# The causal mask of the prompt's attention: added on VectorE in PSUM in place of a bf16 matmul

## The chip, the cores and the metric

The kernel runs on one core of a Trainium2 chip, as one launch. Its time is the device time of that core in microseconds. The program is one inference step of a two-layer decoder trunk; the change touches one stage of the second layer.

## The reference, cut to what matters

The second layer's attention has three branches. For the prompt (512 positions, 16 query heads of 128 channels, 4 key/value heads) two of them come down to plain causal attention: the selected branch takes the 16 best of at most 8 blocks, so all, and the window of 512 positions spans the whole prompt. The third works on the means of 64-token blocks.

```python
def masked_softmax(s, mask):
    p = jax.nn.softmax(jnp.where(mask, s, NEG_INF), axis=-1)
    return p * mask
...
    s_s = jnp.einsum('btgrd,bgtmd->bgrtm', q, k_sel, preferred_element_type=jnp.float32) * scale
    p_s = masked_softmax(s_s, sel_ok)          # sel_ok: tok <= q_pos
    o_s = jnp.einsum('bgrtm,bgtmd->btgrd', p_s, v_sel)
...
    s_w = jnp.einsum('btgrd,blgd->bgrtl', q, kw, preferred_element_type=jnp.float32) * scale
    p_w = masked_softmax(s_w, w_ok)            # w_ok: 0 <= q_pos - w_pos < 512
    o_w = jnp.einsum('bgrtl,blgd->btgrd', p_w, vw)
    return gates[..., 0:1] * o_c + gates[..., 1:2] * o_s + gates[..., 2:3] * o_w
```

## The kernel before, in words

Each engine has its own instruction stream, written out by hand, and the streams meet in counting semaphores. The order of work on an engine is the order in its stream. Most of the program is projections by `main` (line 369), with the fp32 product made of three fp32r ones. The second layer then does the attention of the 8 sample rows and after it, in its own stage, the attention of the prompt; the output projection follows.

The prompt's stage loops over the 4 key/value groups. A group has 4 heads (e) by 2 branches (br) by 4 blocks of 128 queries (j): 32 units w, with e = w // 8, br = (w // 4) % 2, j = w % 4. A unit of block j has (j + 1) x 128 keys, so the blocks above the diagonal are never computed; only the last 128 columns, the diagonal block, need a mask. Scores go to `aux` (X), four PSUM banks used in turn; `main` (MP) holds the transposed probabilities and the outputs.

- PE, lines 1036 to 1126. `score(w)` multiplies queries by keys (line 1042), with `start=True, stop=False`, and then adds the mask to the diagonal block by a second matmul (line 1045) of a bf16 identity (`ident_bf`, IDB) and the bf16 mask (`causal_bf`, CAB: 0 on and below the diagonal, -1e30 above), which signals `s4_done`. In its turn w PE does `score(w + 3)`, the transposes of the probabilities of w (line 1108), and one piece of the value product (line 1084) of the last finished row of units; `finish` (line 1093) adds the compressed branch once in eight units. The scores of w wait for the exponential of w - 4, which reads the same bank; the transposes wait for `p4_scaled`.
- VectorE, lines 1915 to 1998. In turn w it does `max4(w + 2)`, the negated row maximum (line 1966), then the reciprocal of the row sum of w (line 1976) and the scaling of its probabilities by that and the gate (line 1977). Behind some units stand query scalings (line 1929), pieces of the compressed branch's softmax (lines 1937 to 1959), and the multiply of a finished head (lines 1995 and 1996). `seq5.do` issues an instruction and makes VectorE wait for its semaphore before it goes on; it stands where the next instruction reads the result. `seq5.loop` and the `assert` count such instructions for a turn of the loop.
- ScalarE, lines 1388 to 1409. In turn w it does the exponential of w + 2 (line 1394) and copies the transposed probabilities of w out of PSUM (line 1407).
- In front of the stage VectorE waits for three constants, makes the bf16 copies of the mask and the identity (lines 1917 and 1918), clears a tile (line 1920) and begins with the first queries; PE waits for both copies (line 1030).

Of the kernel before, what the change touches and what calls it, by code (L numbers as in the profile page):

```python
# [21 lines left out]
BF16 = mybir.dt.bfloat16  # L22
I32 = mybir.dt.int32
ALU = mybir.AluOpType
# [3 lines left out]
P = 128  # L28
# [3 lines left out]
NS = 8  # L32
# [87 lines left out]
def build(nc, I, O, xT_scr, x1_scr, szT_scr):  # L120
    ctx = ExitStack()
    with ctx:
# [4 lines left out]
        def at(name, off, shape, dt=F32):  # L127
            size = int(np.prod(shape[1:])) * (2 if dt == BF16 else 4)
            assert base + off + size <= LIMIT, (name, base + off + size, LIMIT)
            t_ = nc.alloc_sbuf_tensor_at(name, shape, dt, offset=base + off)  # L130
            return t_, off + (size + 31) // 32 * 32


        o = 0
        H_OFF = o
        HH, o = at("act_hi", o, [P, KT, T], F32R)
        HL, o = at("act_lo", o, [P, KT, T], F32R)
        WHL_OFF = o
        WH, o = at("w_hi", o, [P, 2, KT, P], F32R)
        WL, o = at("w_lo", o, [P, 2, KT, P], F32R)  # L140
        RAW_OFF = o
        RAW, o = at("w_raw", o, [P, 2, KT, P])
        A, o = at("act", o, [P, KT, T])
        ident, o = at("ident", o, [P, P])
        PTAB, _ = at("page_table", o, [1, P], I32)
        ones, o = at("ones", o, [P, P])
        g_even, o = at("gain_even", o, [P, KT])
        g_odd, o = at("gain_odd", o, [P, KT])
        eps_t, o = at("eps", o, [P, 1])
        mhalf, o = at("minus_half", o, [P, 8])  # L150
        BSUM_OFF = o
        BSUM, o = at("block_sum", o, [P, 2, 1024])
        ROW, o = at("block_row", o, [P, 2, 64], I32)
        ROW0, o = at("block_row0", o, [P, 64])
        TBI, o = at("table_rows", o, [P, 2], I32)
        TBF, o = at("table_rows_f", o, [P, 2])
        RS, o = at("rstd", o, [P, T])
        SSQ, o = at("row_sumsq", o, [P, 5, 2])
        RST, o = at("row_rstd", o, [P, 5])
# [3 lines left out]
        o = R_OFF  # L163
        VG, o = at("v_gain", o, [P, AH * P])
        BS, o = at("b_spatial", o, [P, AH * P])
        WST, o = at("w_spatial_t", o, [P, AH, P])
# [25 lines left out]
        o = E_OFF  # L192
# [102 lines left out]
        CMX, o = at("cmp_mx", o, [P, TT, REP])  # L295
        CSM, o = at("cmp_sm", o, [P, TT, REP])
        CAU, o = at("causal", o, [P, P])
        CAB, o = at("causal_bf", o, [P, P], BF16)
        IDB, o = at("ident_bf", o, [P, P], BF16)
        AMX, o = at("a_max", o, [P, 8])  # L300
        ASM, o = at("a_sum", o, [P, 8])
        AW, o = at("a_w", o, [P, 8])
# [8 lines left out]
        def sem(name):  # L311
            if name not in sems:
                sems[name] = ctx.enter_context(nc.semaphore(name))
            return sems[name]
# [7 lines left out]
        def wait(eng, s, v):  # L322

            eng.wait_ge(s, v)
            if not isinstance(v, int):
                eng.sem_inc(held, 1)
# [270 lines left out]
        def _(pe):  # L597
# [429 lines left out]


            pe.wait_ge(sem("os_done"), NS + 1)
            pe.wait_ge(sem("attn_ready"), 2)  # L1030
            pe.sem_inc(sem("p4_turned"), 4)
            pe.sem_inc(sem("pv4"), 2)
            pe.sem_inc(sem("o_done"), 1)
# [4 lines left out]
            with pe.Fori(0, KV) as i:  # L1038
                def score(w):
                    e, br, j = unit(w)  # L1040
                    wait(pe, sem("p4_exp"), 32 * i + w + 1)
                    nc.tensor.matmul(X[:, w % 4, 0:(j + 1) * P], QC[:, e, j * P:(j + 1) * P],  # L1042
                                     KTS[:, br, bass.ds(i, 1), 0:(j + 1) * P].rearrange("p a t -> p (a t)"),
                                     start=True, stop=False)
                    nc.tensor.matmul(X[:, w % 4, j * P:(j + 1) * P], IDB[:], CAB[:], start=False,  # L1045
                                     stop=True).then_inc(sem("s4_done"), 1)

                cmp_bank = MP[:, 1, 1, :]  # L1050

                def cmp_scores():
                    wait(pe, sem("group_static"), 2 * i + 2)
                    wait(pe, sem("qc_ready"), 4 * i + 4)
                    wait(pe, sem("o_used"), 4 * i + 2)
                    for e in range(REP):
                        ins = nc.tensor.matmul(MP[32 * e:32 * e + 32, 1, 1, :], KMG[:], QC[:, e, :], start=True,
                                               stop=True)
                    ins.then_inc(sem("c4_scored"), 1)

                def cmp_turn():
                    wait(pe, sem("c4_rows"), i + 1)
                    for j in range(TT):
                        ins = nc.tensor.transpose(cmp_bank[:, j * P:(j + 1) * P], CS[:, j * P:(j + 1) * P], ident[:])
                    ins.then_inc(sem("c4_turned"), 1)

                def cmp_turn_back():
                    wait(pe, sem("c4_probs"), i + 1)
                    for j in range(TT):
                        ins = nc.tensor.transpose(cmp_bank[:, j * P:(j + 1) * P],  # L1070
                                                  CPP[:, j].rearrange("p e n -> p (e n)"), ident[:])
                    ins.then_inc(sem("c4_back"), 1)

                def values(w, m):

                    e, br, j = unit(w)
                    o_ = MP[:, 1, e % 2, :]
                    if w == 3 and m == 0:
                        wait(pe, sem("vals_landed"), VALS_LANDED + 32 * i + 32)
                    if m == 0:  # L1080
                        if br == 0:
                            wait(pe, sem("o_used"), 4 * i + e + 1)
                        wait(pe, sem("pt4_evac"), 32 * i + w + 3)
                    ins = nc.tensor.matmul(o_[:, m * P:SEQ], VB[:, br, m, :], PT_[:, br, m, m * P:SEQ],  # L1084
                                           start=(br == 0 and m == 0), stop=False)
                    if m == TT - 1:
                        ins.then_inc(sem("pv4"), 1)

                def finish(e):

                    if e == 0:
                        wait(pe, sem("c4_probs_t"), i + 1)
                    nc.tensor.matmul(MP[:, 1, e % 2, :], VMG[32 * e:32 * e + 32, :], CPX[32 * e:32 * e + 32, :],
                                     start=False, stop=True).then_inc(sem("o_done"), 1)

                wait(pe, sem("qc_ready"), 4 * i + 1)
                for w in range(3):
                    score(w)
                for w in range(32):
                    e, br, j = unit(w)  # L1100
                    if w + 3 < 32:
                        if w + 3 == 8:
                            wait(pe, sem("qc_ready"), 4 * i + 4)
                        score(w + 3)
                    wait(pe, sem("p4_scaled"), 32 * i + w + 9)
                    wait(pe, sem("pt4_evac"), 32 * i + w + 1)
                    for m in range(j + 1):
                        ins = nc.tensor.transpose(MP[:, 0, w % 2, m * P:(m + 1) * P],  # L1108
                                                  PR[:, w % 4, m * P:(m + 1) * P], ident[:])
                    ins.then_inc(sem("p4_turned"), 1)  # L1110
                    if w % 8 == 4 and w >= 12:
                        finish(w // 8 - 1)
                    if w >= 4:
                        values(w // 4 * 4 - 1, w % 4)
                    if w == 3:
                        cmp_scores()
                    if w == 5:
                        cmp_turn()
                    if w == 10:
                        cmp_turn_back()  # L1120
                for m in range(TT):
                    values(31, m)
                finish(3)
# [331 lines left out]
        def _(dve):  # L1455
# [458 lines left out]

            dve.wait_ge(sem("os_done"), NS + 1)
            dve.wait_ge(sem("attn_consts"), 48)
            nc.vector.tensor_copy(CAB[:], CAU[:]).then_inc(sem("attn_ready"), 1)
            nc.vector.tensor_copy(IDB[:], ident[:]).then_inc(sem("attn_ready"), 1)
            seq5 = Seq(dve, "dve_step", SEQ4 + 5 * NS)
            seq5.do(nc.vector.memset(CPP[:], 0.0))  # L1920
            dve.sem_inc(sem("p4_scaled"), 8)
            dve.sem_inc(sem("o_used"), 2)
            with dve.Fori(0, KV) as i:
                seq5.loop(i, 7 + 31 + 4, SEQ4 + 5 * NS + 1)

                wait(dve, sem("pv4"), 8 * i + 2)

# [35 lines left out]
                def max4(w):  # L1963
                    j = w % 4
                    wait(dve, sem("s4_done"), 32 * i + w + 1)
                    nc.vector.tensor_reduce(AMX[:, w % 8:w % 8 + 1], X[:, w % 4, 0:(j + 1) * P], AX.X, ALU.max,  # L1966
                                            negate=True).then_inc(sem("max4"), 1)

# [2 lines left out]
                for w in range(32):  # L1971
# [19 lines left out]
                    for e2 in ([e - 1] if w % 8 == 5 and e >= 1 else []) + ([3] if w == 31 else []):  # L1991
# [3 lines left out]
                        seq5.do(nc.vector.tensor_tensor(a[:, SEQ:T], a[:, SEQ:T], SZH[:, e2 % 2, SEQ:T], ALU.mult))  # L1995
                        nc.vector.tensor_tensor(a[:, 0:SEQ], MP[:, 1, e2 % 2, :], SZH[:, e2 % 2, 0:SEQ],
                                                ALU.mult).then_inc(sem("o_used"), 1)
                assert seq5.n == 42, seq5.n


            dve.sem_inc(held, 1)
# [280 lines left out]
```

## Time and profile before

| | us |
|---|---|
| median of 3 runs (2250.96 to 2258.96) | 2257.95 |
| the profiled execution's own time | 2259.36 |
| its span | 2257.7 |
| the prompt's attention within the span (1765.0 to 2051.5) | 286.5 |
| PE busy, whole span | 2067.5 |
| VectorE (DVE) busy, whole span | 847.7 |
| ScalarE (ACT) busy, whole span | 628.7 |

How to read it: PE is the matmul, PEld its weight load. A row of the timeline has start, duration, engine, line and instruction; brackets tell how long the engine was idle before it and what ended that. Times are microseconds from the span's start. A matmul's duration holds the pipeline's depth, so neighbours overlap; the chain of waits shows what each adds to the path. "Granted clock" (PEclk) is the share of full speed that TensorE was given.

### The profile page before, as it was taken

What the parts mean: (1) busy time and instruction counts of PE and PEld (TensorE: products, weight loads), DVE (VectorE), ACT (ScalarE), POOL (GpSimd) and SP (SyncE); (2) the same over time, 40 slices, a digit from 0 to 9 for tenths busy, and PEclk for the clock granted to TensorE, in tenths of its full rate; (3) what the DMA queues carried; (4) which work ended last, traced back from release to release, by engine and by line L of the source; (5) the groups of instructions that cost most, each with busy time, mean ns of one, the idle gap of its engine ahead of it and who ended that gap; (6) DMA issues with size and microseconds to landing.
All of it is one profiled execution on the core that took longest, in us unless ns stands there. A gap on an engine that the chain in (4) does not pass through costs nothing.

```text
span 2257.7 us, 46585 instructions
## 1 busy us (share of the span) xinstructions
PE 2067.5 (92%) x16944; PEld 1881.1 (83%) x16944; DVE 847.7 (38%) x1243; ACT 628.7 (28%) x981; POOL 640.9 (28%) x711
## 2 busy tenths in 40 slices
PE   4999999999999999999999999977776788888999
PEld 4999999999999999999999999844544444547999
DVE  3453423436333533332333323232322455654221
ACT  5211111113222321211222222243342344544121
POOL 2444444354200356554555300022222000000000
PEclk7999999999999999999999999998898899999999
DMA  7789989888846486677232443488887100003452
GB/s 236 185 180 203 193 184 195 189 180 184 207 132 186 150 238 178 202 190 167 75 93 65 112 119 107 139 284 294 263 300 234 42 24 29 15 23 102 128 140 80
DMA packets 348671, 352.61 MB, mean 156 GB/s; under 512 B 15065, under 2 KB 286610, under 8 KB 347762
## 3 DMA queue, kind: packets, MB, share of 16 engines
q1 hardware_dynamic: 296914, 212.80, 32.5%
q0 software_dynamic: 38560, 128.54, 24.6%
q10 hardware_dynamic: 13072, 9.57, 1.4%
q8 instruction: 82, 1.34, 0.2%
q14 instruction: 43, 0.35, 0.1%
HBM read 327.31 MB, written 40.76 MB: 163 GB/s over the span
## 4 chain that ended last, share of the span: by engine, by line
PE 73%; DMA 11%; issue 7%; DVE 3%; POOL 3%; SPq 1%; ACT 1%; DVEq 1%; POOLq 0%; ACTq 0%
PE main L369 57%; DMA block_sum<-cache_cmp_kv,block_row 6%; PE aux L1042 3%; DMA sel_k_b<-cache_sel_kv 2%; PE aux L930 2%; PE main L1084 2%; PE main L1108 2%; DMA w_raw<-w_in_even 1%; PE main L981 1%; POOL block_sum L2093 1%; POOL v_norm L2120 1%; PE aux L768 1%; PE aux L942 1%; SPq L429 1%; DVE probs L1977 1%
## 5 line engine op out<-in xcount | busy, mean ns | idle before, releaser
L369 PE MATMUL main<-act_hi,w_hi 128*128 128x260 f32 x4128 | 843.7, 286 | 14.3 <-DVE act_lo L589 6.6
L369 PE MATMUL main<-act_hi,w_lo 128*128 128x260 f32 x4128 | 835.1, 284 | 0.0
L369 PE MATMUL main<-act_lo,w_hi 128*128 128x260 f32 x4128 | 833.3, 284 | 0.0
L369 PEld LDWEIGHTS main<-act_hi,w_hi 128*128 128x128 f32 x4128 | 639.9, 190 | 17.7 <-DVE w_lo L357 9.7
L369 PEld LDWEIGHTS main<-act_hi,w_lo 128*128 128x128 f32 x4128 | 639.3, 189 | 0.0
L369 PEld LDWEIGHTS main<-act_lo,w_hi 128*128 128x128 f32 x4128 | 638.3, 189 | 0.0
L357 DVE TENSOR_TENSOR w_lo<-w_raw,w_hi 128x2048 fp32r<-128x2048 f32 x129 | 295.2, 2288 | 155.1 <-ACT w_hi L352 144.8
L352 ACT CAST w_hi<-w_raw 128x2048 fp32r<-128x2048 f32 x129 | 245.9, 1906 | 261.6 <-PE main L369 214.5
L2093 POOL DMA_INDIRECT block_sum<-cache_cmp_kv,block_row x128 | 236.5, 1848 | 238.5 <-DMA block_sum<-cache_cmp_kv,block_row 224.6
L2220 POOL DMA_DIRECT2D sel_v<-cache_sel_kv x120 | 64.6, 539 | 394.6 <-issue 269.8
L1364 ACT COPY sel_k_t<-aux 128x512 f32<-128x512 f32 x160 | 89.7, 586 | 127.8 <-PE aux L930 127.1
L1042 PE MATMUL aux<-k_t,q_cmp 128*128 x256 | 99.5, 478 | 21.0 <-DVE q_cmp L1929 20.7
L1508 DVE TENSOR_TENSOR head_t<-main,rstd 128x520 f32<-128x520 f32 x40 | 28.0, 699 | 229.3 <-PE main L369 227.2
L2172 POOL TENSOR_TENSOR head_rows<-head_rows,qk_gain 128x640 f32<-128x640 f32 x28 | 89.6, 3202 | 30.2 <-DVE head_rows L1684 30.2
L1285 ACT ACTIVATE head_sq<-aux 128x640 f32<-128x640 f32 x28 | 19.7, 705 | 268.2 <-PE aux L768 268.2
L1084 PE MATMUL main<-probs_t,v_static 128*128 128x512 f32 (+3 forms) x256 | 90.7, 444 | 2.5 <-ACT probs_t L1407 2.5
L1108 PEld LDWEIGHTS main<-ident,probs 128*128 128x128 f32 x320 | 34.6, 140 | 68.6 <-issue 67.0
L1394 ACT ACTIVATE probs<-aux,a_max 128x128 f32<-128x128 f32 (+3 forms) x128 | 67.7, 529 | 83.1 <-DVE a_max L1966 82.5
L1042 PEld LDWEIGHTS aux<-k_t,q_cmp 128*128 128x128 f32 x256 | 47.6, 209 | 49.0 <-issue 42.3
L1108 PE MATMUL main<-ident,probs 128*128 128x128 f32 x320 | 58.8, 282 | 27.3 <-DVE probs L1977 23.8
L1407 ACT COPY probs_t<-main 128x128 f32<-128x128 f32 (+3 forms) x128 | 54.5, 426 | 98.6 <-PE main L1108 98.6
L1966 DVE TENSOR_REDUCE a_max<-aux 128x1 f32<-128x128 f32 (+3 forms) x128 | 62.7, 490 | 48.2 <-PE aux L1045 45.9
(295 smaller groups left out, 1688.1 us busy)
## 6 DMA issues: line engine op xcount, KB each, us to landing
w_raw<-w_in_odd SPq DMA_DIRECT2D x56, 1024.0 KB, 5.7
w_raw<-w_in_even SPq DMA_DIRECT2D x39, 1024.0 KB, 5.9
sel_v<-cache_sel_kv POOLq DMA_DIRECT2D x120, 256.0 KB, 3.8
w_raw<-w_out_even SPq DMA_DIRECT2D x16, 1024.0 KB, 7.4
sel_k_a<-cache_sel_kv SPq DMA_DIRECT2D x64, 256.0 KB, 5.4
sel_k_b<-cache_sel_kv SPq DMA_DIRECT2D x64, 256.0 KB, 5.1
w_raw<-w_out_odd SPq DMA_DIRECT2D x16, 1024.0 KB, 6.7
win_kv_sample_out<-state_win_kv SPq DMA_DIRECT2D x8, 2044.0 KB, 11.8
```

What stands on the lines that cost most here:

```text
L352: nc.scalar.copy(WH[:, slot], RAW[:, slot]).then_inc(w_hi, 1)
L357: nc.vector.tensor_tensor(WL[:, slot], RAW[:, slot], WH[:, slot].bitcast(F32), ALU.subtract).then_inc(w_split, 1)
L369: ins = nc.tensor.matmul(MP[:, slot, b, 0:HALF], w_[:, slot, k, :], x_[:, k, b * HALF:(b + 1) * HALF], start=(k == 0 and q == 0), stop=(k ...
L1042: nc.tensor.matmul(X[:, w % 4, 0:(j + 1) * P], QC[:, e, j * P:(j + 1) * P], KTS[:, br, bass.ds(i, 1), 0:(j + 1) * P].rearrange("p a t -> p ...
L1084: ins = nc.tensor.matmul(o_[:, m * P:SEQ], VB[:, br, m, :], PT_[:, br, m, m * P:SEQ], start=(br == 0 and m == 0), stop=False)
L1108: ins = nc.tensor.transpose(MP[:, 0, w % 2, m * P:(m + 1) * P], PR[:, w % 4, m * P:(m + 1) * P], ident[:])
L1364: nc.scalar.copy(SKT[:, b % 2, :, (t_ % 4) * P:(t_ % 4 + 1) * P], X[:, t_ % 2, :].rearrange("p (g t) -> p g t", g=KV)).then_inc(sem("k_eva ...
L1394: nc.scalar.activation(PR[:, w % 4, 0:(j + 1) * P], X[:, w % 4, 0:(j + 1) * P], ACT.Exp, bias=AMX[:, w % 8:w % 8 + 1], accum_out=ASM[:, w ...
L1966: nc.vector.tensor_reduce(AMX[:, w % 8:w % 8 + 1], X[:, w % 4, 0:(j + 1) * P], AX.X, ALU.max, negate=True).then_inc(sem("max4"), 1)
L2093: nc.gpsimd.indirect_dma_start(out=BSUM[:, r], out_offset=None, in_=cmp_rows, in_offset=bass.IndirectOffsetOnAxis(ap=ROW[:, r, n:n + 1], a ...
L2172: pseq2.do(nc.gpsimd.tensor_tensor(kn, kn, GQ[:, gain].unsqueeze(1).to_broadcast([P, 5, P]), ALU.mult))
L2220: nc.gpsimd.dma_start(SV[:, j], page[:, 512:1024]).then_inc(sem("vals_landed"), 16)
```

## The change

The mask is no longer added by PE. The score product becomes a matmul of its own (`start=True, stop=True`) and signals `s4_done`. VectorE adds the fp32 mask (`causal`, CAU) to the diagonal block in PSUM, in place, waits for that add, and takes the maximum as before. The bf16 copies, their buffers and PE's wait for them go; VectorE's own step count grows by 32 for a group.

```diff
-        CAB, o = at("causal_bf", o, [P, P], BF16)
-        IDB, o = at("ident_bf", o, [P, P], BF16)
@@ PE, in front of the stage
             pe.wait_ge(sem("os_done"), NS + 1)
-            pe.wait_ge(sem("attn_ready"), 2)
@@ PE, score(w)
                     nc.tensor.matmul(X[:, w % 4, 0:(j + 1) * P], QC[:, e, j * P:(j + 1) * P],
                                      KTS[:, br, bass.ds(i, 1), 0:(j + 1) * P].rearrange("p a t -> p (a t)"),
-                                     start=True, stop=False)
-                    nc.tensor.matmul(X[:, w % 4, j * P:(j + 1) * P], IDB[:], CAB[:], start=False,
-                                     stop=True).then_inc(sem("s4_done"), 1)
+                                     start=True, stop=True).then_inc(sem("s4_done"), 1)
@@ VectorE, in front of the stage
             dve.wait_ge(sem("attn_consts"), 48)
-            nc.vector.tensor_copy(CAB[:], CAU[:]).then_inc(sem("attn_ready"), 1)
-            nc.vector.tensor_copy(IDB[:], ident[:]).then_inc(sem("attn_ready"), 1)
@@
-                seq5.loop(i, 7 + 31 + 4, SEQ4 + 5 * NS + 1)
+                seq5.loop(i, 7 + 31 + 4 + 32, SEQ4 + 5 * NS + 1)
@@ VectorE, max4(w)
                     wait(dve, sem("s4_done"), 32 * i + w + 1)
+                    diag = X[:, w % 4, j * P:(j + 1) * P]
+                    seq5.do(nc.vector.tensor_tensor(diag, diag, CAU[:], ALU.add))
                     nc.vector.tensor_reduce(AMX[:, w % 8:w % 8 + 1], X[:, w % 4, 0:(j + 1) * P], AX.X, ALU.max,
                                             negate=True).then_inc(sem("max4"), 1)
@@
-                assert seq5.n == 42, seq5.n
+                assert seq5.n == 74, seq5.n
```

## Rows read from the trace of the kernel before

**Rows 1.** The page: PE's busy time, and the chain that ended last by engine.
```profile
PE 2067.5 (92%) x16944; PEld 1881.1 (83%) x16944; DVE 847.7 (38%) x1243; ACT 628.7 (28%) x981; POOL 640.9 (28%) x711
...
PE 73%; DMA 11%; issue 7%; DVE 3%; POOL 3%; SPq 1%; ACT 1%; DVEq 1%; POOLq 0%; ACTq 0%
```

**Rows 2.** Stretches, one per key/value group: length, busy time by engine, clock, DMA.
```profile
1765.00:1838.60 73.60, 59.53 (x264) 34.10 (x264) 40.75 (x121) 31.98 (x97) 3.94 (x8) 0.94 0.11 33
1838.60:1910.79 72.19, 59.34 (x264) 34.05 (x264) 39.88 (x118) 31.98 (x97) 1.92 (x4) 0.95 0.08 24
1910.79:1982.90 72.11, 59.18 (x264) 33.95 (x264) 39.92 (x119) 31.97 (x97) 1.92 (x4) 0.97 0.08 21
1982.90:2051.50 68.60, 60.20 (x264) 34.35 (x264) 39.13 (x116) 31.98 (x97) 0.00 (x0) 0.95 0.18 52
```

**Rows 3.** Waits in the second group: total us, times, longest us.
```profile
DVE a_max L1966 <- PE aux L1045: 11.3, 18, 1.6
...
PE main L1108 <- DVE probs L1977: 6.0, 12, 1.3
```

**Rows 4.** Timeline of VectorE and PE, units 20, 21, 24, 26, 28.
```profile
1882.58 1.12 PE L1093 MATMUL main<-cmp_probs_t,v_mean_static 32*128 32x512 f32 x2
...
1883.65 0.41 DVE L1977 TENSOR_SCALAR probs<-probs,a_w,gate_rows 128x256 f32<-128x256 f32 x1 [0.24 <-DVE a_w L1976]
...
1884.87 0.39 PE L1108 MATMUL main<-ident,probs 128*128 128x128 f32 x2
...
1889.26 0.35 DVE L1977 TENSOR_SCALAR probs<-probs,a_w,gate_rows 128x128 f32<-128x128 f32 x1 [0.24 <-DVE a_w L1976]
...
1889.90 0.30 PE L1108 MATMUL main<-ident,probs 128*128 128x128 f32 x1
...
1892.19 0.48 DVE L1977 TENSOR_SCALAR probs<-probs,a_w,gate_rows 128x384 f32<-128x384 f32 x1 [0.24 <-DVE a_w L1976]
...
1893.13 0.50 PE L1108 MATMUL main<-ident,probs 128*128 128x128 f32 x3
...
1895.79 0.34 DVE L1977 TENSOR_SCALAR probs<-probs,a_w,gate_rows 128x128 f32<-128x128 f32 x1 [0.24 <-DVE a_w L1976]
...
1896.63 0.28 PE L1108 MATMUL main<-ident,probs 128*128 128x128 f32 x1
...
1896.84 1.12 PE L1093 MATMUL main<-cmp_probs_t,v_mean_static 32*128 32x512 f32 x2
```

**Rows 5.** Groups by form, second group: busy us, mean ns, idle before.
```profile
L1045 PE MATMUL aux<-causal_bf,ident_bf 128*128 128x128 bf16 x32 | 7.3, 228 | 0.0
```

**Rows 6.** Chain of waits: start us, us on the chain, what.
```profile
1880.63 0.06 PE aux L1045
...
2052.93 1.91 ACT w_hi L352
```

**Rows 7.** Timeline at the stage's head.
```profile
1764.99 0.23 DVE L1917 CAST causal_bf<-causal 128x128 bf16<-128x128 f32 x1 [2.97 <-DMA causal<-consts]
...
1765.41 0.48 DVE L1920 MEMSET cmp_probs<- 128x512 f32 x1
```

**Rows 8.** Timeline of VectorE: neighbours without and with a wait.
```profile
1853.36 0.41 DVE L1977 TENSOR_SCALAR probs<-probs,a_w,gate_rows 128x256 f32<-128x256 f32 x1 [0.24 <-DVE a_w L1976]
1853.69 0.28 DVE L1966 TENSOR_REDUCE a_max<-aux 128x1 f32<-128x128 f32 x1
...
1857.45 0.29 DVE L1942 TENSOR_TENSOR cmp_x<-main,cmp_bias 128x128 f32<-128x128 f32 x1
1857.89 0.29 DVE L1943 TENSOR_REDUCE cmp_mx<-cmp_x 128x16 f32<-128x128 f32 x1 [0.15 <-DVE cmp_x L1942]
```

**Rows 9.** VectorE's waits, 1838.6 to 1868.7, the group's first 16 maxima.
```profile
DVE a_max L1966 <- PE aux L1045: 5.6, 6, 1.6
```

**Rows 10.** Stretches, columns as in rows 2: PE busy, granted clock.
```profile
1640.00:1650.00 10.00, 7.02 (x52) 3.87 (x50) 1.38 (x2) 5.90 (x12) 2.38 (x4) 1.00 0.99 355
...
1840.00:1842.00 2.00, 2.00 (x7) 1.34 (x7) 0.60 (x2) 0.46 (x2) 0.00 (x0) 0.50 0.00 0
```

## The prediction

> **What bounds the kernel now.** I read the page first. PE is busy for 92% of the span, and 73% of the chain that ended last lies on it [rows 1]. That is an average: most of it is the projections, which this change leaves alone. So I cut out the stage that it touches, the prompt's attention, with the view by stretches: four key/value groups that take 73.6, 72.2, 72.1 and 68.6 us [rows 2]. In them PE is busy for 59 to 60 us and VectorE for 39 to 41, so some 12 us of each group are waits on PE even where it is the busiest engine. The waits of one group show where: PE's transposes wait 12 times, 6.0 us, for VectorE's scaled probabilities, and VectorE's maximum waits 18 times, 11.3 us, for PE's scores [rows 3]. Each is late for the other: the stage is bound by a loop through both, with neither saturated. The timeline shows how tight it is. Number the 32 units (head, branch, 128 queries) of a group 0 to 31. In its turn w PE does the scores of w+3, the transposes of w and a piece of the value product; VectorE does the maximum of w+2, then reciprocal and scaling of w. In turn 24 the scaling ends at 1889.26 + 0.35 = 1889.61 and the transposes start at 1889.90, so the hand-over is 0.29 us. In unit 26 it is 1893.13 - 1892.67 = 0.46, in 28 it is 0.50, in 21 it is 0.81 [rows 4]. What lies above 0.29 is slack: 0, 0.17, 0.21 and 0.52 us. So PE starts nearly every unit's transposes as soon as VectorE lets it. The same stretch gives the pace: the product of line 1093 comes at 1882.58 and at 1896.84, 14.26 us for eight units [rows 4], 1.78 for one.
>
> **What is removed.** Of each of the 128 units one bf16 matmul of 128 columns and its weight load. The view by form gives it 228 ns of busy time and 7.3 us for a group [rows 5], but most of that is the pipeline's depth, under its neighbours: the chain of waits charges it 0.06 us where it is on the path [rows 6]. VectorE's maximum can also start 0.06 earlier, since the score product itself now signals. I take 0.06 x 128 = 7.7 us as the most it gives back, and in the loop only where PE's leg counts. The two casts at the stage's head go as well: from the first cast to the memset behind them is 1765.41 - 1764.99 = 0.42 us [rows 7], once, and directly on the path to the first query scaling. The wait for the mask's transfer stays in front of them.
>
> **What is added.** Of each unit one fp32 add of 128x128 by VectorE, from PSUM and SBUF into PSUM, and behind it a wait for VectorE's own semaphore, before the maximum may read it. No add into PSUM is in the trace. Line 1942 is nearest: same shape, same sources, into SBUF, with the same wait behind it. It takes 0.29 us, and the instruction that waits for it starts at 1857.89, 0.44 after it [rows 8]. I take 0.44 per unit. Queued behind the wait on VectorE are this unit's maximum, then the reciprocal and scaling of the unit two places older. ScalarE's exponential waits for the first and PE's transposes for the last. The pure throughput would still fit: per unit VectorE issues a maximum, a reciprocal and a scaling in about 1.2 us out of 1.78, and 0.44 more makes 1.6. It is the loop that does not fit.
>
> By the trace an op that waits costs more than one that doesn't: the maximum at 1853.69 starts 0.33 after the scaling at 1853.36, which itself takes 0.41, so unheld neighbours overlap by 0.08, while behind line 1942 there is a gap of 0.15 [rows 8]. The Trainium skill (VectorE: DVE Perf Modes, The DRAIN you can't avoid) says that the semaphore costs nothing extra and that only the number of ops counts. By that rule the wait is free and an added op is its duration less the overlap; the trace speaks against it, and I keep 0.44. What the free wait would make is the second rival.
>
> **The sum, by delays.** Let D(w) be by how much PE's transposes of unit w come later than before. VectorE's maximum of w+2 needs the scores of w+2, which PE gives just after turn w-2, so they are late by D(w-2) - 0.06; the add makes that + 0.44; the scaling of w follows on the same engine, and then the transposes. So D(w) = D(w-2) + 0.38 less the slack of unit w. Through units 22, 24, 26, 28 that gives 4 x 0.38 - 0 (22, read the same way, has none) - 0 - 0.17 - 0.21 = 1.14 us in eight units. The odd units gain 1.52 - 0.52 = 1.00 and are pulled along. I take 1.1 per eight units. This holds where VectorE waits for PE before the maximum.
>
> In a group's first 16 units it mostly doesn't: besides the units it has the other three query scalings, two copies and the softmax of the compressed branch. Of the 16 maxima in 1838.6 to 1868.7 only 6 waited for PE [rows 9]; 10 followed on VectorE's own work without idle time. There the add is paid in full: 10 x 0.44 = 4.4 us. The first unit of a group has nothing ahead of it and pays 0.38 through score, add, maximum, exponential. At the other waits I take the slack to absorb it. The last 16 units pay 2 x 1.1 = 2.2.
>
> A group: 0.4 + 4.4 + 2.2 = 7.0 us. Four groups: 28. Less 0.4 for the casts: 27.6. Nothing behind the stage hides it: in the chain, ScalarE's split of the output projection's first weights stands at 2052.93, right behind VectorE's last multiply of the last group, and waits for no transfer [rows 6]. The profiled execution took 2259.4 us (span 2257.7), and would take 2287; the median of the runs shown is 1.4 below it, so I forecast **2285 us**, 1.2% more.
>
> **Bounds.** Below: if only the 0.06 counted and every add fell into idle time, -7.7 us; if the mask matmul's whole busy time lay on the path, 7.3 x 4 = -29 us. Above: if no wait absorbed anything and the wait cost the 0.24 us that stands behind the reciprocal, in brackets [rows 4], (0.29 + 0.24 - 0.06) x 128 = +60 us. Between these 0.44 with the slacks read off is nearest to rows of the same kind. The forecast's own range, with the add at 0.38 to 0.55, is +18 to +40 us: 2276 to 2298.
>
> **Rivals.**
> 1. *PE is the bound, VectorE's idle time takes the add* (the other side). In 72 us VectorE idles for over 30, and PE, with one weight load and one matmul less per unit, sets a shorter pace. Gain 7.7 us: 2250; with the whole busy time of line 1045 2229. It decides if the handed-over slack is over 0.38 us in most units. For it: 11.3 us of waits for PE [rows 3] against 14.1 us of adds. Against it: of the four slacks read, one is over 0.38. Chance 0.12 (0.07 by more than 0.5%).
> 2. *The wait is free.* Then the add costs 0.29 - 0.08 = 0.21, and a step of the loop 0.15: 10 x 0.21 + 0.15 + 2 x (4 x 0.15 - 0.38) = 2.7 us a group, +10.3 in all: 2268. This is the page's rule told above; the gap behind line 1942 speaks against it, but an add into PSUM may be cheaper than one into SBUF. Chance 0.15, half of it within 0.5%.
> 3. *Nothing is absorbed.* Every unit pays 0.38 or more: 49 to 60 us, 2307 to 2318. It needs a gap as behind the reciprocal and slacks that vanish once ScalarE is late as well. Chance 0.06.
> 4. *PE's clock falls.* At a group's head, after PE's idle, its granted clock is 0.50, one of its two levels [rows 10], 1.2 GHz, and the first scores run at that rate. With more waits PE would be busy for some 57 of 79 us. If that brought the low level to the first 12 units, where a PE leg is some 1.5 us, it would cost about 12 x 1.0 us a group, +48 on top: 2333. Against: 7.0 busy us in 10 stood at a clock of 1.00 [rows 10], about the same share. The skill (TensorE: Matmul & The Clock Gate, HAM oscillation — how this bites in real kernels) warns that waits inside a matmul stream bring back the low rate; the row has waits and the full rate. Chance 0.03.
>
> **Chances.** Forecast 0.64, rivals 0.12, 0.15, 0.06, 0.03. Half a per cent, 11 us, is about what a measurement of this kernel tells from no change. Faster 0.07; same 0.05 + 0.07 = 0.12; slower 0.64 + 0.08 + 0.06 + 0.03 = 0.81. The range 2263 to 2303 leaves out rival 1, the parts of 3 and 4 beyond, and little else: 0.20.
>
> **What would show it.** A group takes 78 to 80 us instead of 72. The add's row has about 290 ns, and the maximum starts 0.44 after it. VectorE's waits for PE before the add fall from 11.3 us to about half; PE's transposes wait for the scaling two or three times as long as 6.0. Eight late units take 15.4 us instead of 14.26, and most of the loss stands in the first half of each group. PE's clock stays. Everything in front of and behind the stage is as before. The forecast is wrong if the add with its wait takes 0.3 or less, or if the late units' pace stays at 14.3.

## The result: 1.4% slower, and the profile after

The changed kernel takes 2284.28 us (median of 4 runs, 2280.74 to 2286.74), the kernel before 2256.65 beside it; the ratio is 1.0138, 95% interval 1.0113 to 1.0164. The forecast was 2285 and slower. Nearly all of it lies in the prompt's attention. I measure that stage from the first query scaling to the start of the last head's multiply on VectorE: 1766.56 to 2052.00 before, 285.4 us, and 1760.12 to 2073.72 after, 313.6 us. That is +28.2; the forecast's sum for it was 28. The profiled spans differ by 21.4 us only, because the stage began 6.4 us earlier in the changed kernel's profiled execution; over all fourteen profiled executions of this document that start lies anywhere between 1755.7 and 1770.1. The medians are 27.6 us apart.

The page of the changed kernel, its first line and the chain by engine. PE's share of the chain went from 73 to 69%, VectorE's from 3 to 5 [rows 1]:

```profile
PE 2064.7 (91%) x16816; PEld 1871.7 (82%) x16816; DVE 881.3 (39%) x1369; ACT 630.5 (28%) x981; POOL 644.4 (28%) x711
...
PE 69%; DMA 11%; issue 8%; DVE 5%; POOL 3%; SPq 1%; ACT 1%; DVEq 1%; POOLq 0%; ACTq 0%
```

Its four groups by stretches (columns as in [rows 2]). From query scaling to query scaling each is 6.8 to 7.7 us longer (the first stretch of [rows 2] began 1.6 us earlier, with the casts). VectorE is busy some 8 to 9 us more, PE for about the same time. The mean clock is 0.93 to 0.94 in place of 0.94 to 0.97; the part on the clock below shows where that comes from:

```profile
1760.12:1839.03 78.91, 59.49 (x232) 32.21 (x232) 48.56 (x150) 32.70 (x97) 1.94 (x4) 0.93 0.09 26
1839.03:1917.97 78.94, 59.22 (x232) 32.41 (x232) 48.56 (x150) 32.61 (x97) 1.92 (x4) 0.93 0.07 21
1917.97:1997.73 79.76, 60.25 (x232) 32.72 (x232) 48.57 (x150) 32.43 (x97) 1.92 (x4) 0.93 0.07 20
1997.73:2073.72 75.99, 59.77 (x232) 32.44 (x232) 47.87 (x149) 32.53 (x97) 0.00 (x0) 0.94 0.17 47
```

Its waits in the second group. Against [rows 3] the larger wait is now the other one: PE's transposes wait 13.7 us in place of 6.0, VectorE 6.6 in place of 11.3:

```profile
PE main L1103 <- DVE probs L1972: 13.7, 18, 1.9
...
DVE aux L1960 <- PE aux L1039: 6.6, 11, 1.5
```

Its timeline on the two engines in that group (L1960 the add, L1961 the maximum, L1972 the scaling, L1103 the transposes, L1991 the head's multiply, which comes once in eight units). The maximum starts 0.44 us after the add. The transposes of unit 21 start 1890.39 - 1890.08 = 0.31 after the scaling ended, those of unit 26 0.33 and of unit 28 0.30, so the slacks of [rows 4] are gone. Eight units in the middle of the group (between the first, second and third multiply) take 15.77 and 16.17 us, where the multiplies before the change stand 14.29 and 14.33 apart:

```profile
1874.57 0.69 DVE L1991 TENSOR_TENSOR act<-main,sz_head 128x512 f32 x1 [0.41 <-DVE act L1990]
...
1889.67 0.41 DVE L1972 TENSOR_SCALAR probs<-probs,a_w,gate_rows 128x256 f32<-128x256 f32 x1 [0.24 <-DVE a_w L1971]
1890.34 0.69 DVE L1991 TENSOR_TENSOR act<-main,sz_head 128x512 f32 x1
1890.39 0.41 PE L1103 MATMUL main<-ident,probs 128*128 128x128 f32 x2
1890.94 0.29 DVE L1960 TENSOR_TENSOR aux<-aux,causal 128x128 f32<-128x128 f32 x1
1891.38 0.29 DVE L1961 TENSOR_REDUCE a_max<-aux 128x1 f32<-128x128 f32 x1
...
1899.47 0.48 DVE L1972 TENSOR_SCALAR probs<-probs,a_w,gate_rows 128x384 f32<-128x384 f32 x1 [0.24 <-DVE a_w L1971]
1900.28 0.52 PE L1103 MATMUL main<-ident,probs 128*128 128x128 f32 x3
...
1903.39 0.34 DVE L1972 TENSOR_SCALAR probs<-probs,a_w,gate_rows 128x128 f32<-128x128 f32 x1 [0.24 <-DVE a_w L1971]
1904.03 0.30 PE L1103 MATMUL main<-ident,probs 128*128 128x128 f32 x1
...
1906.51 0.69 DVE L1991 TENSOR_TENSOR act<-main,sz_head 128x512 f32 x1
```

### The profile page after: what moved, and what is told of

Its sections match the earlier page's. It is cut to its first block, busy times and chain, and to the rows that moved or that the text cites. A ratio compares the mean times of both kernels' runs of the same rounds, so it can differ in the third digit from the quotient of the medians.

```text
span 2279.1 us, 46711 instructions
## 1 busy us (share of the span) xinstructions
PE 2064.7 (91%) x16816; PEld 1871.7 (82%) x16816; DVE 881.3 (39%) x1369; ACT 630.5 (28%) x981; POOL 644.4 (28%) x711
## 4 chain that ended last, share of the span: by engine, by line
PE 69%; DMA 11%; issue 8%; DVE 5%; POOL 3%; SPq 1%; ACT 1%; DVEq 1%; POOLq 0%; ACTq 0%
PE main L367 56%; DMA block_sum<-cache_cmp_kv,block_row 7%; PE aux L928 2%; DMA sel_k_b<-cache_sel_kv 2%; PE aux L1039 2%; DMA w_raw<-w_in_even 1%; PE main L979 1%; PE main L1103 1%; PE main L1079 1%; DVE probs L1972 1%; DVE aux L1960 1%; PE aux L940 1%; POOL v_norm L2115 1%; DMA win_v<-win_kv_sample_out 1%; PE aux L766 1%
## 5 line engine op out<-in xcount | busy, mean ns | idle before, releaser
L1103 PEld LDWEIGHTS main<-ident,probs 128*128 128x128 f32 x320 | 36.6, 146 | 116.2 <-issue 115.3
L1103 PE MATMUL main<-ident,probs 128*128 128x128 f32 x320 | 61.9, 294 | 55.5 <-DVE probs L1972 54.9
```

## The experiments

All in one table first; the stage is measured as above, in one profiled execution of each kernel; the ratio is that of the whole time to the kernel before on the same chip. The stage is the finer measure: whole times of the kernel before scatter by 7 to 17 us on one chip. Of its own scatter the first three groups of one kernel tell, which do the same work: they differ by 0.1 to 1.9 us.

| kernel | stage us | against before | ratio, 95% interval |
|---|---|---|---|
| before | 285.4 | | |
| the change | 313.6 | +28.2 | 1.0138 (1.0113 to 1.0164) |
| e1: no mask at all | 283.2 | -2.3 | 1.0003 (0.9986 to 1.0020) |
| e2: matmul and add | 317.4 | +32.0 | 1.0145 (1.0108 to 1.0182) |
| e3: spare op, waited for | 316.2 | +30.8 | 1.0139 (1.0098 to 1.0181) |
| e4: spare op, no wait | 299.8 | +14.4 | 1.0051 (1.0033 to 1.0070) |
| e5: two adds | 351.5 | +66.0 | 1.0302 (1.0264 to 1.0339) |
| e6: change, one wait | 287.9 | +2.4 | 1.0022 (1.0004 to 1.0041) |
| e7: before, reordered | 277.2 | -8.3 | 0.9981 (0.9965 to 0.9998) |
| e8: add in units 0 to 15 | 301.9 | +16.5 | one run, 1.0025 |
| e9: add in units 16 to 31 | 296.8 | +11.3 | one run, 1.0034 |
| e10: two mask matmuls | 292.1 | +6.7 | one run, 1.0022 |
| e11: before, reciprocal first | 265.2 | -20.2 | 0.9903 (0.9875 to 0.9930) |
| e12: change, reciprocal first | 284.5 | -0.9 | 1.0004 (0.9988 to 1.0021) |

**Is it the add, or the matmul that went?** e1 takes the matmul out and puts nothing in its place, so it leaves out the causal mask of the diagonal blocks; e2 puts the add in and keeps the matmul. Here and below the step counts of `seq5.loop` and the `assert` follow the edit and are not shown.

```diff
@@ e1, score(w)
-                                     start=True, stop=False)
-                    nc.tensor.matmul(X[:, w % 4, j * P:(j + 1) * P], IDB[:], CAB[:], start=False,
-                                     stop=True).then_inc(sem("s4_done"), 1)
+                                     start=True, stop=True).then_inc(sem("s4_done"), 1)
@@ e2, max4(w)
+                    diag = X[:, w % 4, j * P:(j + 1) * P]
+                    seq5.do(nc.vector.tensor_tensor(diag, diag, CAU[:], ALU.add))
```

> The kernel before with the mask matmul taken out and nothing in its place: these scores stay unmasked (left out: the causal mask of the diagonal blocks). Theory (the loop through VectorE and PE sets the pace): PE's leg is 0.06 us shorter per unit, and only that comes back; a step of two units falls by 0.06, less where VectorE is the late one: about 1 us a group, 72.2 to 71.2, in all -4 us (a ratio of 0.998). Rival (PE is the bound): the whole 0.06 x 128 = 7.7 us, up to 29 us if the row's full 228 ns is on the path, so 70.3 to 64.9 us a group.

> The kernel before with VectorE's add and its wait put in as well, the mask matmul kept (the mask is added twice, so masked scores are -2e30 and the output is the same). Theory: the add alone makes the loss, and the matmul's 0.06 us only adds to PE's leg: 31 us over the kernel before (27.6 of the change plus the 4 of the first run), 80 us a group. Rival (the loss has to do with the matmul gone: another accumulation form, a changed hand-over of scores to VectorE): with the matmul kept, the time is near that of before, under +10 us.

Without the mask the stage is 2.3 us shorter and the whole time the same. That rules out that PE's matmul is what the stage pays for. With both it is 32.0 us longer, more than with the change. The loss comes from putting the add in, not from taking the matmul out.

**Is it the write into PSUM, the op or its wait?** e3 puts a spare op with the add's shape and sources in the add's place, e4 the same without the wait.

```diff
@@ e3, max4(w); JK is a spare SBUF tile of four slots
+                    seq5.do(nc.vector.tensor_tensor(JK[:, w % 4], X[:, w % 4, j * P:(j + 1) * P], CAU[:], ALU.add))
@@ e4
+                    nc.vector.tensor_tensor(JK[:, w % 4], X[:, w % 4, j * P:(j + 1) * P], CAU[:], ALU.add)
```

> The kernel before with one more VectorE op per unit at the place of the add: the same shape and sources (PSUM scores plus mask), but written to a spare SBUF tile that nobody reads, and with VectorE's own wait behind it. Mask matmul kept. Theory (0.29 us plus 0.15 of gap in VectorE's part of the loop, whatever it computes): +31 us as with both, 80 us a group. Rival (writing PSUM in place, or the bank shared with PE, is what costs): less than half of that, under +15 us.

> As the third run, but nothing waits for the spare op. Theory (a held successor costs the gap and the lost overlap, 0.44 against 0.21 us per op): 0.15 to 0.21 us per step, 3 to 3.5 us a group, +13 us in all. Rival (the wait is free, only the count of ops matters, as the Trainium skill has it in VectorE: DVE Perf Modes, The DRAIN you can't avoid): the same as the third run.

An op that changes nothing costs 30.8 us when it is waited for. Its match is e2, which also keeps the matmul and costs 32.0, so the write into PSUM and what is computed matter by some 1 us at most. Without the wait it costs 14.4. The timeline of VectorE in e3 (L1967 the spare op, L1968 the maximum), 0.43 from start to start (0.42 to 0.44 in all 128):

```profile
1897.10 0.28 DVE L1967 TENSOR_TENSOR spare<-aux,causal 128x128 f32<-128x128 f32 x1
1897.53 0.29 DVE L1968 TENSOR_REDUCE a_max<-aux 128x1 f32<-128x128 f32 x1
```

and in e4, 0.21 (0.20 or 0.21 in all 128):

```profile
1882.82 0.29 DVE L1967 TENSOR_TENSOR spare<-aux,causal 128x128 f32<-128x128 f32 x1
1883.03 0.28 DVE L1968 TENSOR_REDUCE a_max<-aux 128x1 f32<-128x128 f32 x1
```

So more than half of the price is the wait. The Trainium skill (VectorE: DVE Perf Modes, The DRAIN you can't avoid) reports that eight copies with a semaphore after each took as long as eight with one at the end, so that the semaphore cost nothing extra there. These two kernels, which differ only in the wait, say 0.22 us per op and 16.4 us in the stage; for these short ops the measurement decides against it.

**Does it go on in proportion?** e5 does the changed kernel's add twice.

```diff
                     seq5.do(nc.vector.tensor_tensor(diag, diag, CAU[:], ALU.add))
+                    seq5.do(nc.vector.tensor_tensor(diag, diag, CAU[:], ALU.add))
```

> The changed kernel with the add and its wait done twice per unit (the mask is added twice, the output is the same). Theory: 0.44 us more in VectorE's part. The slack is used up by the first add, and VectorE's own work of a unit becomes 1.2 + 0.88 = 2.1 us, longer than PE's 1.8: nearly every unit pays in full, about +10 us a group, 89 us, +40 us over the changed kernel, +67 over the kernel before. Rival (the first add cost by something that happens once per unit, as the changed hand-over): well under the first step, +20 us or less.

The second add costs 37.9 us, near the 40 expected; the first cost 28.2. Paid in full, 128 adds of 0.44 would be 56. The second meets less slack than the first, and the rival, something that happens once per unit, is out.

**Can the wait be hidden?** e6 takes the changed kernel, e7 the one before, and both take the reciprocal of w ahead of the maximum of w + 2. `seq5.go` issues without waiting, `seq5.settle` waits for all issued so far, and `row_max(w)` is `max4(w)` without its wait for the scores.

```diff
@@ e6, a turn of VectorE (e7: the same without the add, and settle behind the maximum)
                     if w + 2 < 32:
-                        max4(w + 2)
+                        wait(dve, sem("s4_done"), 32 * i + w + 3)
+                        jj = (w + 2) % 4
+                        diag = X[:, jj, jj * P:(jj + 1) * P]
+                        seq5.go(nc.vector.tensor_tensor(diag, diag, CAU[:], ALU.add))
                     wait(dve, sem("p4_exp"), 32 * i + w + 5)
-                    seq5.do(nc.vector.reciprocal(AW[:, w % 8:w % 8 + 1], ASM[:, w % 8:w % 8 + 1]))
+                    seq5.go(nc.vector.reciprocal(AW[:, w % 8:w % 8 + 1], ASM[:, w % 8:w % 8 + 1]))
+                    seq5.settle()
+                    if w + 2 < 32:
+                        row_max(w + 2)
```

> The changed kernel with VectorE's order in a turn changed: the add of w+2, then the reciprocal of w, one wait for both, then the maximum of w+2 and the scaling of w. Same ops, one wait in place of two. Theory (what counts is the length of VectorE's chain per turn, waits included): it falls by 0.15 of gap and some overlap, about 0.24 us, so as an add of 0.20: +9 us over the kernel before, 74.5 us a group, 18 us under the changed kernel. Rival (only the count of ops matters): no change from the changed kernel, 79 us a group.

> The kernel before with VectorE's order changed alike: the reciprocal of w, then the maximum of w+2, then the wait for the reciprocal, then the scaling. The gap of 0.24 us behind the reciprocal falls under the maximum. Theory (the loop has no slack, so a shorter VectorE leg is a shorter stage): about 0.28 us per unit off, partly taken by PE becoming the bound: 3.5 to 4 us a group, -15 us under the kernel before, 68.5 us a group. Rival 1 of the prediction (PE is the bound, VectorE has idle time): no change, within 3 us. A third case: the maximum comes later by the reciprocal, and ScalarE's exponential with it; then up to 2 us a group slower.

e6 has every op of the changed kernel and takes back 25.7 of its 28.2 us; I had expected 18. e7 gains 8.3 in the stage where I expected 15; its whole time says 4 us, with an interval from 0.5 to 8. Its waits on VectorE in the second group show where the rest is: the reciprocal stood behind the wait for the scores, so it waited there, and for ScalarE's exponential, which was not in time any more. That the later maximum had made the exponential late is read from the order of the ops, not tested:

```profile
DVE a_w L1988 <- PE aux L1052: 10.2, 15, 1.5
...
DVE a_w L1988 <- ACT probs L1401: 5.4, 8, 1.0
```

**Where in a group?** e8 and e9 add on VectorE in one half of each group's units and keep the matmul in the other.

```diff
@@ e8 (e9: w >= 16), PE, score(w), in part: no mask matmul in the units that have the add
+                    if not (w < 16):
+                        last = nc.tensor.matmul(X[:, w % 4, j * P:(j + 1) * P], IDB[:], CAB[:], start=False,
+                                                stop=True)
@@ VectorE, max4(w)
+                    if w < 16:
+                        diag = X[:, w % 4, j * P:(j + 1) * P]
+                        seq5.do(nc.vector.tensor_tensor(diag, diag, CAU[:], ALU.add))
```

> The kernel before with VectorE's add for the first 16 units of each group; units 16 to 31 keep the mask matmul. Forecast by the prediction's sum: 0.4 + 4.4 = 4.8 us a group, +19 us over four. From the trace of the changed kernel, by the multiplies of the first two heads: 4.07 us by the first and a part of the next 1.5 (its adds of units 14 and 15), so 4.5 to 5 us a group, +18 to +20 us, and the last two heads at 14.3 us each as before. Rival (the add's cost comes back later in the group, as VectorE's lead grows again): under +3 us a group.

> The same with the add for units 16 to 31 alone. By the prediction's sum 2.2 us a group, +9 over four. From the trace of the changed kernel, where the two late heads grew by 1.5 and 1.8 us and the tail lost 0.3 to 0.6, the growth is 2 to 3 us a group, +8 to +12. The loop theory wants the two halves to add up to the change's 28 us in the stage; if they come to much less, slack is shared between the halves, if to more, something is paid once in each.

16.5 and 11.3 us, 4.1 and 2.8 a group; e8 was expected at 18 to 20, e9 at 8 to 12. Together they make 27.8 against the change's 28.2, so to within a few us the halves don't share slack. These are stages of one execution each: the whole times rose by 5.6 and 7.8 us only, and in e8 the stage began 10.8 us earlier than in the kernel before.

**The other way on PE.** e10 does the mask matmul twice.

```diff
+                    nc.tensor.matmul(X[:, w % 4, j * P:(j + 1) * P], IDB[:], CAB[:], start=False, stop=False)
                     nc.tensor.matmul(X[:, w % 4, j * P:(j + 1) * P], IDB[:], CAB[:], start=False,
                                      stop=True).then_inc(sem("s4_done"), 1)
```

> The kernel before with the mask matmul done twice per unit (masked scores at -2e30, output the same). Theory: PE's leg grows by 0.06 us per unit; taking one out gave 2.3 us in the stage, so one more costs 2 to 4 us in the stage. Rival (the matmul's row of 228 ns counts): +29 us.

+6.7, more than expected. A part of it isn't the matmul. The heads of the third and fourth group, from the first query scaling to the first multiply, took 33.4 and 33.5 us, those of the first two 32.2 and 31.9. Stretches of e10, with columns as in [rows 2], the second group's first head without its start, and 8 us near the start of the third group's:

```profile
1844.00:1869.00 25.00, 21.01 (x114) 12.79 (x114) 16.60 (x51) 12.87 (x39) 0.00 (x0) 1.00 0.00 0
...
1917.00:1925.00 8.00, 6.56 (x34) 3.75 (x32) 4.65 (x15) 3.88 (x12) 0.00 (x0) 0.79 0.00 0
```

PE's granted clock stayed at its lower level for a part of the second one. Against the kernel before (31.6, 31.5, 31.5, 31.9 us) the first two heads grew by 0.6 and 0.4 us, these by 2.0 and 1.7: some 2.7 us more over the two groups, which leaves 4 for the matmul. It is one execution; whether the second matmul or chance kept the clock down stays open.

**The clock.** The same question has to be put to the change, since the prediction said that PE's clock stays. Ten microseconds of the second and third group, from 6 us behind the group's first query scaling, before:

```profile
1844.60:1854.60 10.00, 7.62 (x39) 3.97 (x40) 7.03 (x22) 5.01 (x16) 0.00 (x0) 1.00 0.00 0
1916.79:1926.79 10.00, 7.67 (x39) 3.97 (x40) 7.06 (x22) 5.05 (x18) 0.00 (x0) 1.00 0.00 0
```

and after the change:

```profile
1845.03:1855.03 10.00, 8.06 (x31) 4.02 (x31) 7.29 (x22) 4.36 (x14) 0.00 (x0) 0.83 0.00 0
1923.97:1933.97 10.00, 8.36 (x28) 3.95 (x29) 6.45 (x21) 3.88 (x13) 0.00 (x0) 0.66 0.00 0
```

The same stretch in all four groups, with the time from the query scaling to the first multiply:

| kernel | granted clock, 6 to 16 us | first head, us |
|---|---|---|
| before | 1.00, 1.00, 1.00, 0.93 | 31.6, 31.5, 31.5, 31.9 |
| the change | 0.83, 0.83, 0.66, 0.81 | 35.4, 35.5, 36.4, 35.8 |
| e1 | 0.83, 0.83, 0.83, 0.83 | 31.6, 31.5, 31.5, 31.4 |
| e3 | 1.00, 0.80, 0.83, 0.83 | 36.2, 36.4, 36.2, 36.9 |
| e8 | 0.66, 0.82, 0.66, 0.66 | 36.5, 35.9, 37.2, 36.3 |
| e10 | 1.00, 1.00, 0.80, 0.79 | 32.2, 31.9, 33.4, 33.5 |
| e12 (below) | 0.83, 1.00, 0.83, 0.83 | 32.5, 31.7, 32.3, 32.0 |

So the clock did not stay: after the change it is at its lower level for a part of these ten microseconds in every group. The add alone doesn't bring that, for e1 has it without any add. From 20 us behind the query scaling on, the clock is 1.00 in every group of every kernel here, so the pace of the late units has nothing to do with it. Its price can be read from groups of one kernel: 0.83 in place of 1.00 goes with 0.4 to 0.9 us in e12 and with 0.05 to 0.3 in e3, 0.66 in place of 0.83 with some 0.9 in the changed kernel. By these rows, and less the 0.4 us that the last group had of it before, I estimate 1 to 4 of the change's 28.2 us; the estimate is coarse, since first heads differ by up to 0.6 us at the same clock (e3). What brings the lower level back was not tried.

**A version that beats both.** In e11 the reciprocal goes ahead of the wait for the scores as well.

```diff
@@ e11, a turn of VectorE in the kernel before
-                    if w + 2 < 32:
-                        max4(w + 2)
                     wait(dve, sem("p4_exp"), 32 * i + w + 5)
-                    seq5.do(nc.vector.reciprocal(AW[:, w % 8:w % 8 + 1], ASM[:, w % 8:w % 8 + 1]))
+                    seq5.go(nc.vector.reciprocal(AW[:, w % 8:w % 8 + 1], ASM[:, w % 8:w % 8 + 1]))
+                    if w + 2 < 32:
+                        wait(dve, sem("s4_done"), 32 * i + w + 3)
+                        row_max(w + 2)
+                    seq5.settle()
```

> As the kernel before with the reciprocal ahead of the maximum, but VectorE now takes the reciprocal of w before it waits for the scores of w+2, not after. In the trace of that run the reciprocal, not the maximum, waited 10.2 us a group for the scores. Theory: the reciprocal moves into that wait, VectorE's part of the loop is maximum plus scaling, 0.15 to 0.2 us a unit shorter where it waited (about half of them), 1.5 to 3 us a group: the stage at 266 to 271 us against 277 there and 285 before, the time 14 to 19 us under the kernel before. Rival (PE is the bound by now, at 13.9 us for eight units): no change against that run, 277 us.

2233.19 us (2231.73 to 2241.52), 1.0% under the kernel before; the stage is 265.2, just under the 266 to 271 expected. PE as the bound would have meant no change against e7. Its timeline on VectorE: the reciprocal (L1986) fits in the idle time before the maximum (L1978), and the scaling (L1991) follows with no gap of 0.24:

```profile
1872.02 0.15 DVE L1986 RECIPROCAL a_w<-a_sum 128x1 f32<-128x1 f32 x1
1872.76 0.56 DVE L1978 TENSOR_REDUCE a_max<-aux 128x1 f32<-128x384 f32 x1 [0.59 <-PE aux L1052]
1873.23 0.34 DVE L1991 TENSOR_SCALAR probs<-probs,a_w,gate_rows 128x128 f32<-128x128 f32 x1
```

**The change on top of that.** e12 is e11's order with the add.

```diff
@@ e12, a turn of VectorE in the changed kernel
-                    if w + 2 < 32:
-                        max4(w + 2)
                     wait(dve, sem("p4_exp"), 32 * i + w + 5)
-                    seq5.do(nc.vector.reciprocal(AW[:, w % 8:w % 8 + 1], ASM[:, w % 8:w % 8 + 1]))
+                    seq5.go(nc.vector.reciprocal(AW[:, w % 8:w % 8 + 1], ASM[:, w % 8:w % 8 + 1]))
+                    if w + 2 < 32:
+                        wait(dve, sem("s4_done"), 32 * i + w + 3)
+                        jj = (w + 2) % 4
+                        diag = X[:, jj, jj * P:(jj + 1) * P]
+                        seq5.go(nc.vector.tensor_tensor(diag, diag, CAU[:], ALU.add))
+                    seq5.settle()
+                    if w + 2 < 32:
+                        row_max(w + 2)
```

> The changed kernel with VectorE's turn as: the reciprocal of w, the wait for the scores of w+2, the add, one wait for both, the maximum, the scaling. Against the last run it differs as the changed kernel from the one before: add on VectorE in place of the mask matmul. In that run's trace PE hardly waits for VectorE, VectorE waits 0.5 to 0.9 us before most maxima, and eight units take 13.1 us. Theory (the change costs only what the slack of the loop doesn't hold): the loop there is a PE leg of 1.6, hand-overs of 0.45, and 0.8 us of maximum and scaling, 2.85 us against 2 x 1.64 = 3.28, so 0.4 us of slack for two units, about what the add takes (0.44 less 0.06). The late units stay at 13 to 13.5 us for eight; the first third of a group, where VectorE has other work, loses 1 to 2 us. Stage 265 to 275 us against 265 there and 314 in the changed kernel; the time 10 to 20 us under the kernel before. Rival (the add costs 28 us wherever it is put, by its own duration): stage 293 us, the time 8 us over the kernel before.

The stage is 284.5, 19.3 over e11: the expectation of 265 to 275 was a miss. The change costs less than the 28.2 it cost in the old order (in the order of e7 and e6 it costs 10.7, where the reciprocal behind the add fills a part of its wait), but I had counted on 0.4 us of slack for two units, and the waits of e12's second group show that it isn't there: PE waits for the scaling again, and ScalarE for the maximum, which the add has made late:

```profile
ACT probs L1396 <- DVE a_max L1973: 7.7, 12, 1.8
PE main L1110 <- DVE probs L1990: 7.7, 14, 1.6
```

In e11's second group the same two waits were 3.7 and 2.7 us. My estimate had left ScalarE's part out. Of the 19.3 us 12.4 lie in the four first heads, where e12's clock is lower as well, and 7.9 in the two stretches behind them. How much goes through ScalarE and how much through the scaling was not tried.

## Why the prediction was right, step by step

- *What is removed, 0.06 us a unit at most.* Right. e1 got 2.3 us back out of 7.7. Its eight units between multiplies are 0.22 to 0.30 us shorter than before, and those of e10, with one matmul more, 0.23 to 0.29 longer; four steps of 0.06 are 0.24. The two casts' 0.42 us are too small for any of these runs.
- *The add with its wait costs 0.44 us.* Right: 1890.94 to 1891.38, the same as line 1942's pair in [rows 8], though the add writes PSUM. e3, which writes SBUF, has 0.43. The bound from the reciprocal's gap of 0.24 did not come up.
- *D(w) = D(w-2) + 0.38 less the slack, 1.1 us for eight late units.* Right in kind, low in size. The trace has 1.48 and 1.84 (1890.34 - 1874.57 = 15.77 and 16.17, against 14.29 and 14.33). The step was said to hold where VectorE waits for PE before the maximum. After the change it does so before only 3 of the 8 adds from 1890.94 to 1904.32 (before it, ahead of 6 of the 8 maxima); at the others VectorE comes from its own work, and the add is paid in full. The forecast's pace of 15.4 was 0.4 to 0.8 short. Of the 1.84 up to 0.36 may be no effect of the add: the scaling at 1893.93 starts 0.60 us behind its reciprocal in place of 0.24, which no scaling of that stretch did before.

```profile
1893.18 0.15 DVE L1971 RECIPROCAL a_w<-a_sum 128x1 f32<-128x1 f32 x1
1893.93 0.55 DVE L1972 TENSOR_SCALAR probs<-probs,a_w,gate_rows 128x512 f32<-128x512 f32 x1 [0.60 <-DVE a_w L1971]
```

- *The first 16 units pay 0.4 + 4.4 = 4.8.* High in the change itself: the first heads, which hold these adds, grew by 3.9, 4.1, 5.0 and 3.9 us, and a part of that is the clock, for which the sum had no term. In e8 they grew by 5.0, 4.4, 5.7 and 4.4 at a still lower clock, and the group by 4.1 only, because two later stretches got 0.3 to 0.5 us shorter each. The two copies for the compressed branch waited 0.9 and 0.65 us for PE before, and 0.3 and 0.2 after the change, slack that I had not counted.
- *The end of a group, taken as unchanged.* It gets 0.3 to 0.5 us shorter: from the third multiply to the last one 8.57 us before and 8.23 after (in the second group). The add isn't what does it. Before, the last scaling of the group starts after a pause of 0.59 us behind its reciprocal in place of 0.24 (rows below); the changed kernel has such a pause elsewhere. The stretch takes 8.57 to 8.75 us in the five kernels that have the pause there and 8.23 to 8.28 in the nine that don't, e8 among them, whose units there have no add. What makes the pause was not found. From the last multiply to the next scaling nothing changed but in the second group (3.53 to 3.23).

```profile
1900.09 0.16 DVE L1976 RECIPROCAL a_w<-a_sum 128x1 f32<-128x1 f32 x1
1900.84 0.55 DVE L1977 TENSOR_SCALAR probs<-probs,a_w,gate_rows 128x512 f32<-128x512 f32 x1 [0.59 <-DVE a_w L1976]
```

- *The sum.* 7.0 a group forecast; the four groups grew by 6.87, 6.75, 7.65 and 6.89 us. By e8 and e9 the first half was forecast 0.7 too high and the second 0.6 too low (4.8 and 2.2 against 4.1 and 2.8), so the sum is better than its parts. In the change's own groups the first head grew by 4.2 us on average against 4.8, the two stretches behind it by 3.3 against 2.2, and the end gave back 0.4. That 28 met 28.2 is partly luck: the clock's 1 to 4 us (an estimate) and the pauses were in no term, and errors of both signs cancelled. What is shown is the mechanism, that the add with its wait lengthens VectorE's part of the loop, and the size of its steps to within some tenths of a microsecond.
- *The rivals.* PE as the bound falls with e1, and with e7 and e11, where a shorter VectorE leg alone shortens the stage by 8 and 20 us. The free wait falls with e3 against e4. Nothing absorbed: 49 us or more, against 28.2. The clock: the sign that was given, that PE's clock stays, failed. It is lower in every group's 6 to 16 us, but by nothing like the rival's 48 us; 1 to 4 by the estimate above.

## What to carry to other kernels

When two engines each wait a little for the other, neither is the bound by itself; the loop through both is: moving work from the busier engine to the idler one made this stage slower, since VectorE's leg grew by seven times what PE's gave up (0.44 against 0.06 us). Read the hand-overs unit by unit, subtract the fastest one to get the slack, and price a new op from start to start with its wait. And look for a wait on the engine's own result that some independent op could stand in: ordering the reciprocal ahead gained more (20 us) than leaving the mask out altogether did in the old order (2.3 us).

## What the runs showed that I had not expected

- A wait on VectorE's own result costs 0.22 us an op (0.43 against 0.21 from start to start), and 16.4 us in the stage, over its 128 ops: more than the 14.4 us of the op itself.
- The order of independent ops in VectorE's turn is worth more than one op more or less: e11 against e7 differs only in whether the reciprocal stands before or behind the wait for the scores, and takes 12.0 us less.
- After the pause between groups PE's granted clock rises to 1.00 within 6 to 9 us and stays there in one kernel, and is at its lower level again for a part of the next 10 us in another (0.66 to 0.83 after the change, 1.00 before in three groups of four), at up to 1.5 us a time. Two versions that differ in a few ops can differ by that.
- The same two ops, a reciprocal and the scaling that waits for it, have a pause of 0.24 us between them nearly everywhere and one of about 0.6 at up to two fixed places of a group, which move when the code changes: 0.35 us each that no edit meant to move.
